# Gated-delta layer on eight cores: z's tiles in halves, VectorE's order at a group's end, and four heads of the output projection one group earlier

## Chip, cores and metric

One Trainium2 chip, 8 cores. Each core computes 64 of the 512 tokens of one layer, with all that stands before them, and no core talks to another. The metric is the device time of the slowest core in microseconds, the median over runs. Rows write PE for TensorE (PEld its weight loads), DVE for VectorE, ACT for ScalarE, POOL for GpSimd, SP for SyncE, which issues the DMAs.

## What is computed

One layer of a gated DeltaNet (16 value heads over 8 key heads, width 128, convolution of 4), then a SwiGLU FFN and a norm. Cut to what matters:

```python
proj = h @ w_in                                  # q, k, v, z, b, a
qkv = silu(causal_depthwise_conv(qkv, conv_w))
# 128-token chunks in the kernel; per head:
L = strict_lower((k * beta) @ k.T * decay)
sol = triangular_solve(L + eye, [v * beta, k * beta * exp(gc)])
v_new = u - w @ S;  o = (q * exp(g)) @ S + attn_intra @ v_new
S = S * exp(g_last) + k_dec.T @ v_new
o = rmsnorm(o) * norm_w * silu(z)
x = x + o @ w_out
x = x + (silu(h2 @ w_gate) * (h2 @ w_up)) @ w_down
out = rmsnorm(x)
```

## The kernel before

**Groups.** The work goes by 8 groups g (one key head, two value heads a = 0, 1), four chunks t of 128 tokens each. Ahead of group 0 stand the norms, the gates, q (two tiles of 512 columns) and z's first two tiles. Behind group 7 stand the end of its state chain, the rest of the output projection, and the FFN: five chunks of gate and up (11 weight tiles of 2 MB) and six tiles of down.

**One group** (`delta_rule` of each engine). Eight halves n = 0 to 7 refine the inverse: `spread_solved` (L1732) or the product with a table (L1847) writes pmat on VectorE, PE multiplies (L1097, L1104), ScalarE copies yr (L1473). Odd and even halves are the two value heads. In between run the state chain of group g-1 (`hop`; L1006, L1027, L1034 on PE; rbuf, state, `of` on VectorE), the values' convolution (L1676, va), that of the keys of group g+2 (`convolve_k` at halves 5, 6, 7) and `decayed_keys` (kdec, L1724) at half 7, ahead of `convolve_k`. Then PE transposes (L1115), waits for ScalarE's silu of kf (L1351), turns the keys of g+2 (L926), makes their products in bank 4 (L918), the residual (L1129), the values (L1138) and the refined inverse (L1147), whose readers on VectorE are fmat (L1865) and yfin (L1877). VectorE at the end of the group, before: fmat, `column_factors(g+2)`, `times_decay(g+2)` (eight times L1709, amat), `keep_own_decay`, `of`, yfin, `spread_solved(g+1)`, the copy of the last kv tile (raw, L1630), qhat.

**The fill.** PE's order is written by hand: `FILL`, `FILL_FIRST` and `FILL_LAST` say how many items stand in each step (half0, mid0, ..., window4), `fill_items(g)` which ones: an item is one of the eight k of a tile of kv, three matmuls (L854), or of z (L889), or one head of the output projection, four (L904). From the tile kv (3, 0) on, all of them go through one bank, 6 (`stream_bank`, `stream_free`): the next tile starts when VectorE has taken the last. kv weights are cast by GpSimd, half a tile at a time (whi L804, wlo L806). In group 6 the items are the two kv tiles of group 7, in group 7 heads 0 to 7; four more stand in the state chain behind it (`CHAIN_HEADS`), two behind the last `o`, and the last two behind the last transposition.

**The solve.** The 16 x 16 blocks on the diagonal are solved by GpSimd (23 instructions in four parts, L716, L719, between casts of half tiles and `mask_rows`). Its way: `times_decay(g+2)` in group g makes amat; `store_a` (L572) writes it to DRAM; `load_blocks` (L579) reads blk_a back; GpSimd's `solve(g+2)`; `store_solved` (L585); `load_packed` (L590); and `spread_solved(g+2)` at the end of group g+1.

**The queue.** SP issues every DMA in one order, each behind its waits; the lines are `load_half_wide`, `load_wide` (z and q, L598 and L593), `load_kv_tile` (L560), `load_rows` (L566) and `load_ffn` (L670). Four slots big[0] to big[3] of 2 MB hold q, z, then the output projection's tiles and then FFN tiles; late[0..2] and last[0..1] lie where the kv weights' and the chain's tiles were. `big_used` counts the tiles of big that PE has read: 2 of q, 4 of z, 4 of the output projection.

Of the kernel before, what the change touches and what calls it, by code (L numbers as in the profile page):

```python
# [30 lines left out]
P = 128  # L31
# [15 lines left out]
HALF = 4  # L47
# [33 lines left out]
FILL_LAST = dict(zip(ORDER, [1, 0] * HALVES + [0, 0, 0, 0, 0]))  # L81
# [106 lines left out]
def build(nc, x_tiles, x_own, columns, ba_cols, kv_tiles, wide_tiles, out_tiles, ffn_tiles, down_tiles, fin_w, consts, out, decay_rows,  # L188
          unsolved, solved):
    with ExitStack() as ctx:  # L190
# [179 lines left out]
        def per_token(col):  # L370
# [152 lines left out]
        down_slots = [(late[2], late_in[2], 32), (big[2], big_in[2], 80), (big[3], big_in[3], 64),  # L523
                      (last[0], last_in[0], 32), (last[1], last_in[1], 32), (big[0], big_in[0], 80)]
# [28 lines left out]
        def _(sp):  # L553
# [85 lines left out]
            load_kv_tile(5)  # L639
            sp.wait_ge(big_used, 2)  # L640
            load_wide(1, 5)
            load_kv_tile(6)

            for g in range(GROUPS - 1):
                for u in range(TILES_GROUP):
# [21 lines left out]
            def load_ffn(i):  # L667

                slot, landed, _ = ffn_slots[i]
                sp.dma_start(flat_cols(slot), ffn_tiles[i * P:(i + 1) * P, :]).then_inc(landed, 16)  # L670

            sp.wait_ge(units_used, GROUPS * UNITS_GROUP)
            for i in range(3):
                load_ffn(i)
# [3 lines left out]
            for n in range(NZ):  # L678
                if n == NZ // 2:
                    sp.wait_ge(yf_added, 2 * GROUPS)  # L680
                    sp.wait_ge(vt_done, 2 * GROUPS)
                    sp.wait_ge(kdec_done, 2 * GROUPS)
                    load_ffn(5)
                    load_ffn(6)
                sp.wait_ge(big_used, 2 + NZ + n + 1)
                load_ffn(3 + n if n < NZ // 2 else 5 + n)
# [138 lines left out]
        def _(pe):  # L825
# [55 lines left out]
            def project_z(n, k):  # L881

                st, s = STREAM.index(("z", n)), (n + 2) % SLOTS
                if k == 0:
                    stream_free(st)
                    pe.wait_ge(big_in[s], (32, 16, 32, 32)[n])
# [7 lines left out]
            def project_out(h):  # L894

                s = (h // HALF + 2) % SLOTS
                if h == 0:
                    stream_free(STREAM.index(("out", 0)))
                if h % HALF == 0:
                    pe.wait_ge(big_in[s], 32 if s == 3 else 48)  # L900
                if h % 2 == 0:
                    pe.wait_ge(ost_done, h // 2 + 1)
                for hf in range(2):
# [3 lines left out]
                                          start=(h == 0), stop=(h == HEADS - 1))  # L907
# [262 lines left out]
            ahead = list(range(len(fill_items(GROUPS - 1)), 2 * (GROUPS - 1)))  # L1170
# [410 lines left out]
        def _(dve):  # L1581
# [227 lines left out]

            def delta_rule(g):  # L1810
                is_last = g == GROUPS - 1

                ends = [(end, n) for end, (kind, n) in tile_ends(g) if kind == "kv"]
                left = [0]

                def evac_with(step):

                    while left[0] < len(ends) and ends[left[0]][0] <= items_before(g, step):
                        evac_kv(*ends[left[0]][1])
# [7 lines left out]
                def beside_level(n):  # L1827
# [7 lines left out]
                    if n == HALVES - 1:  # L1835
# [169 lines left out]
```

## Time and profile before

| | us |
|---|---|
| median of 3 runs (477.59 to 483.18) | 478.46 |
| the profiled execution | 477.02 |
| its span on core 0, the slowest | 475.2 |
| spans of cores 1 to 7 | 464.5, 467.2, 472.3, 474.6, 470.5, 473.4, 465.3 |
| PE busy on core 0 | 420.8 |
| VectorE, ScalarE, GpSimd busy | 278.5, 239.1, 228.7 |

The span runs from the first to the last instruction of a core; 1.8 us lie around it. All rows are of core 0. The table says that PE is busy for 89% of the span, which alone doesn't say what sets the end of each stage.

### The profile page before, as it was taken

How to read it: one execution, taken by the hardware profiler on the slowest of the kernel's cores; microseconds unless marked ns; L12 is line 12 of the kernel's file. 1: busy time of each engine (PE TensorE's matmuls, PEld its weight loads, DVE VectorE, ACT ScalarE, POOL GpSimd, SP SyncE). 2: the span in 40 equal slices, each digit the busy share in tenths (PEclk: the TensorE clock that was granted, in tenths of full speed). 3: DMA queues.
4: the chain of work that ended last, by engine and by line, in shares of the span. 5: the costliest groups of instructions: out<-in, count | busy, mean ns of one | idle time of the engine just before them, and what ended most of it. 6: DMA issues, size and time to landing. Idle time of an engine off the chain costs nothing.

```text
span 475.2 us, 6950 instructions; the slowest of 8 cores (464.5 to 475.2 us)
## 1 busy us (share of the span) xinstructions
PE 420.8 (89%) x2439; PEld 300.8 (63%) x2439; DVE 278.5 (59%) x563; ACT 239.1 (50%) x604; POOL 228.7 (48%) x306
## 2 busy tenths in 40 slices
PE   1899979499989899899899979989798999999996
PEld 0565646468877787678688768877675675233432
DVE  1874748655867686687687768668836563100000
ACT  2625652139637855774683784676258451021111
POOL 0662084596389459849956966985900000000000
PEclk9999997969999999999999999999999999999999
DMA  7994396952541345165052034112039759999990
GB/s 172 362 312 149 102 299 174 278 226 57 139 171 57 78 135 221 18 179 222 6 169 65 1 90 109 42 55 52 0 88 363 290 178 309 372 316 336 334 364 28
DMA packets 36227, 82.17 MB, mean 173 GB/s; under 512 B 18080, under 2 KB 27232, under 8 KB 32608
## 3 DMA queue, kind: packets, MB, share of 16 engines
q1 hardware_dynamic: 36192, 81.72, 53.6%
q8 instruction: 20, 0.33, 0.3%
q14 instruction: 15, 0.12, 0.1%
HBM read 76.70 MB, written 5.01 MB: 172 GB/s over the span
## 4 chain that ended last, share of the span: by engine, by line
PE 55%; DVE 20%; DMA 10%; ACT 7%; issue 5%; POOL 3%; SPq 1%; DVEq 0%; ACTq 0%; POOLq 0%
PE bank L854 15%; PE bank L1243 8%; PE bank L1264 4%; PE bank L1104 4%; PE bank L1097 3%; DVE kdec L1724 3%; DMA big<-in_wide_tiles 3%; DVE amat L1709 3%; PE bank L1027 3%; DVE amat L548 3%; PE bank L1129 3%; PE bank L1006 3%; PE bank L904 2%; DMA xt<-in_x_tiles 2%; DVE kf L1676 2%
## 5 line engine op out<-in xcount | busy, mean ns | idle before, releaser
L1473 ACT CAST yr<-bank 128x256 fp32r<-128x256 f32 (+1 forms) x128 | 54.7, 480 | 87.9 <-PE bank L1104 87.9
L854 PE MATMUL bank<-h_hi,wlo 128*128 128x512 f32 x192 | 84.8, 442 | 13.2 <-DVE wlo L1590 9.4
L854 PE MATMUL bank<-h_hi,whi 128*128 128x512 f32 x192 | 77.0, 401 | 0.0
L854 PE MATMUL bank<-h_lo,whi 128*128 128x512 f32 x192 | 76.5, 398 | 0.0
L804 POOL CAST whi<-wraw 128x512 fp32r<-128x512 f32 x47 | 38.9, 828 | 66.1 <-PE bank L854 37.3
L806 POOL TENSOR_TENSOR wlo<-wraw,whi 128x512 fp32r<-128x512 f32 x47 | 62.8, 1336 | 3.8
L854 PEld LDWEIGHTS bank<-h_hi,wlo 128*128 128x128 f32 x192 | 37.1, 193 | 21.1 <-issue 11.9
L1104 PE MATMUL bank<-yr,pmat 128*128 128x256 f32 (+1 forms) x256 | 42.5, 289 | 0.7 <-DVE pmat L1847 0.7
L854 PEld LDWEIGHTS bank<-h_hi,whi 128*128 128x128 f32 x192 | 36.9, 192 | 8.6
L1676 DVE SCALAR_TENSOR_TENSOR va<-raw,cols,va 128x512 f32<-128x512 f32 x48 | 38.5, 856 | 6.0 <-ACT va L1386 6.0
L854 PEld LDWEIGHTS bank<-h_lo,whi 128*128 128x128 f32 x192 | 37.4, 195 | 4.3 <-issue 0.2
L1097 PEld LDWEIGHTS bank<-pmat,yr 128*128 128x128 f32 x192 | 28.2, 196 | 17.3 <-DVE pmat L1732 7.5
L1104 PEld LDWEIGHTS bank<-yr,pmat 128*128 128x128 f32 x256 | 34.8, 194 | 3.9 <-DVE pmat L1847 2.9
L1097 PE MATMUL bank<-pmat,yr 128*128 128x128 f32 x192 | 32.3, 292 | 5.6 <-DVE pmat L1732 4.8
L1847 DVE TENSOR_TENSOR pmat<-bank,cst 128x512 fp32r<-128x512 f32 x48 | 32.4, 679 | 6.6 <-PE bank L1104 6.6
L719 POOL TENSOR_TENSOR blk_t<-blk_t 64x64 f32<-64x64 f32 (+3 forms) x56 | 30.9, 552 | 4.4
L1676 DVE SCALAR_TENSOR_TENSOR kf<-raw,cols,kf 128x512 f32<-128x512 f32 x24 | 27.0, 1125 | 9.5 <-ACT kf L1395 9.3
L716 POOL TENSOR_TENSOR blk_t<-blk_a,blk_x 64x64 f32<-64x64 f32 (+3 forms) x40 | 31.5, 796 | 2.0
L1776 DVE SCALAR_TENSOR_TENSOR rbuf<-bank,gates,vn 128x128 f32<-128x128 f32 x48 | 14.6, 346 | 30.2 <-PE bank L1006 17.8
L889 PE MATMUL bank<-big,h_own 128*64 128x256 f32 x128 | 19.7, 472 | 9.9 <-DMA big<-in_wide_tiles 9.9
L1939 DVE TENSOR_TENSOR acts<-bank,sg 128x256 f32<-128x256 f32 (+1 forms) x6 | 2.4, 402 | 44.5 <-ACT sg L1561 44.5
L1243 PE MATMUL bank<-big,h 128*64 128x512 f32 x64 | 28.3, 595 | 0.0
(224 smaller groups left out, 838.0 us busy)
## 6 DMA issues: line engine op xcount, KB each, us to landing
wraw<-in_kv_tiles SPq DMA_DIRECT2D x23, 512.0 KB, 6.2
big<-in_wide_tiles SPq DMA_DIRECT2D x5, 2048.0 KB, 17.3
late<-in_ffn_tiles SPq DMA_DIRECT2D x5, 2048.0 KB, 14.6
big<-in_out_tiles SPq DMA_DIRECT2D x4, 2048.0 KB, 8.6
big<-in_ffn_tiles SPq DMA_DIRECT2D x4, 2048.0 KB, 11.6
dcmat<-decay_rows SPq DMA_DIRECT2D x8, 512.0 KB, 5.7
unsolved<-amat SPq DMA_DIRECT2D x8, 512.0 KB, 3.5
last<-in_ffn_tiles SPq DMA_DIRECT2D x2, 2048.0 KB, 14.0
```

What stands on the lines that cost most here:

```text
L716: nc.gpsimd.tensor_tensor(tmp, wide(first, shape), wide(second, shape), ALU.mult).then_inc(solve_step, 1)
L719: nc.gpsimd.tensor_tensor(out, first, second, ALU.add).then_inc(solve_step, 1)
L804: nc.gpsimd.tensor_copy(whi[slot][:, :, :], wraw[n % RAW_RING][:, ks, :]).then_inc(hi_ready, 1)
L806: nc.gpsimd.tensor_tensor(wlo[n % RAW_RING][:, ks, :], wraw[n % RAW_RING][:, ks, :], whi[slot][:, :, :].bitcast(F32), ALU.subtract).then_i ...
L854: mm = nc.tensor.matmul(bank[stream_bank(st)][:, :], w, r[:, k, :], start=(k == 0 and j == 0), stop=(k == KD - 1 and j == 2))
L889: mm = nc.tensor.matmul(bank[stream_bank(st)][a * OWN:(a + 1) * OWN, 0:2 * P], h_own[:, k, P - OWN:P], heads[:, :, a, :], start=(k == 0), ...
L1097: mm = nc.tensor.matmul(b4[a][:, t, :], yr[:, a, t, 1, :], pmat[:, a, t, :], start=True, stop=True)
L1104: mm = nc.tensor.matmul(dst, pmat[:, a, t, :], src, start=True, stop=True)
L1243: mm = nc.tensor.matmul(bank[c % 3][j * OWN:(j + 1) * OWN, 0:width], h2[:, k % HALF, k // HALF, :], slot[:, k, cols], start=(n == 0), stop ...
L1473: op = nc.scalar.copy(yr[:, a, 2 * hf:2 * hf + 2, 0:parts, :], pair[:, :, 0:parts, :])
L1676: nc.vector.scalar_tensor_tensor(out=acc, in0=src, scalar=cw[:, g, 1 + tile, j:j + 1], in1=acc, op0=ALU.mult, op1=ALU.add).then_inc(done i ...
L1847: nc.vector.tensor_tensor(pmat[:, a, :, :], b4[a][:, :, :], over_tiles(LEVEL0 + i - 1), ALU.mult).then_inc(pm_done, 1)
```

## The change

Three parts.

1. *z in halves.* z's second tile (slot 3) and fourth tile (slot 1) are loaded in halves, spread over SP's order; kv tile 5 goes ahead of `store_solved(0)`. The first half of the fourth tile waits for q's second tile to be used, the second half stands where the whole stood.
2. *VectorE.* In half 7, `decayed_keys` goes behind `convolve_k`. At the end of a group, `spread_solved(g+1)` goes right behind `column_factors(g+2)`, and `times_decay(g+2)` with `keep_own_decay` behind qhat, to the very end.
3. *Heads 0 to 3 in group 6.* They are the first four items of group 6 and use bank 6 as a tile of their own; VectorE adds them to x1 (`add_first_heads`). Group 7 fills in six heads, 4 to 9, four more stand in the chain, none behind the last `o`. The slot of the first four heads, big[2], takes FFN tile 0 in group 6; the order of the other slots follows.

```diff
-FILL_LAST = dict(zip(ORDER, [1, 0] * HALVES + [0, 0, 0, 0, 0]))
+FILL_LAST = dict(zip(ORDER, [1, 0, 1, 0, 1, 0, 1, 0, 1, 0, 0, 0, 1, 0, 0, 0] + [0, 0, 0, 0, 0]))
...
     if g == GROUPS - 1:
-        return [("out", 0, h) for h in range(sum(FILL_LAST.values()))]
+        return [("out", 1, h) for h in range(HALF, HALF + sum(FILL_LAST.values()))]
...
-    return [(kind, n, k) for kind, n in tiles for k in range(KD)]
+    first = [("out", 0, h) for h in range(HALF)] if g == GROUPS - 2 else []
+    return first + [(kind, n, k) for kind, n in tiles for k in range(KD)]
...
-        ffn_slots = [(late[0], late_in[0], 16), (late[1], late_in[1], 16), (late[2], late_in[2], 16),
-                     (big[2], big_in[2], 64), (big[3], big_in[3], 48), (last[0], last_in[0], 16), (last[1], last_in[1], 16),
-                     (big[0], big_in[0], 64), (big[1], big_in[1], 64),
-                     (late[0], late_in[0], 32), (late[1], late_in[1], 32)]
...
+        ffn_slots = [(big[2], big_in[2], 64), (late[0], late_in[0], 16), (late[1], late_in[1], 16), (late[2], late_in[2], 16),
+                     (big[3], big_in[3], 64), (big[0], big_in[0], 64), (last[0], last_in[0], 16), (last[1], last_in[1], 16),
+                     (big[1], big_in[1], 80), (big[2], big_in[2], 80), (late[0], late_in[0], 32)]
...
             load_half_wide(2, 2, 1)
+            sp.wait_ge(x_squared, KD)
+            sp.wait_ge(h_own_ready, KD)
+            load_half_wide(3, 3, 0)
             store_a(0)
             load_blocks(0)
+            load_half_wide(3, 3, 1)
             load_rows(1)
-            sp.wait_ge(x_squared, KD)
-            sp.wait_ge(h_own_ready, KD)
-            load_wide(3, 3)
             sp.wait_ge(big_used, 1)
             load_wide(0, 4)
+            load_kv_tile(5)
+            sp.wait_ge(big_used, 2)
+            load_half_wide(1, 5, 0)
             store_solved(0)
             load_packed(0)
             store_a(1)
             load_rows(2)
             load_blocks(1)
-            load_kv_tile(5)
-            sp.wait_ge(big_used, 2)
-            load_wide(1, 5)
+            load_half_wide(1, 5, 1)
             load_kv_tile(6)
...
+                    if u == 0 and g == GROUPS - 2:
+                        sp.wait_ge(big_used, 3 + NZ)
+                        load_ffn(0)
...
             sp.wait_ge(units_used, GROUPS * UNITS_GROUP)
-            for i in range(3):
+            for i in range(1, 4):
                 load_ffn(i)
...
+            for n in range(1, 3):
+                sp.wait_ge(big_used, 3 + NZ + n)
+                load_ffn(3 + n)
+            sp.wait_ge(yf_added, 2 * GROUPS)
...
+            load_ffn(6)
+            load_ffn(7)
+            sp.wait_ge(big_used, 6 + NZ)
+            load_ffn(8)
...
+            def add_first_heads():
+
+                dve.wait_ge(tail_in, 16)
+                dve.wait_ge(big_used, 3 + NZ)
+                nc.vector.tensor_tensor(x1[:, :], bank[OUT_BANK][:, :], x1[:, :], ALU.add).then_inc(own_evac, 1)
...
-                    if n == HALVES - 1:
-                        decayed_keys(g)
                     if n == UNIT_HALF and g + 1 < GROUPS:
                         unit_plus_n(dve, nc.vector, g + 1)
                     if n in K_TAPS and g + 2 < GROUPS:
                         convolve_k(g + 2, CONV - 2 - K_TAPS.index(n))
+                    if n == HALVES - 1:
+                        decayed_keys(g)
...
                 if g + 2 < GROUPS:
                     column_factors(g + 2)
-                    times_decay(g + 2)
-                    for a in range(2):
-                        keep_own_decay(g + 2, a)
+                if not is_last:
+                    spread_solved(g + 1)
                 if g > 0:
                     hop(g - 1, "o", NT - 1)
...
-                if not is_last:
-                    spread_solved(g + 1)
                 evac_with("window4")
...
+                if g + 2 < GROUPS:
+                    times_decay(g + 2)
+                    for a in range(2):
+                        keep_own_decay(g + 2, a)
```

## Rows read from the trace of the kernel before

**Rows 1.** The page, parts 2 and 4: granted clock by slice of 11.9 us; the chain that ended last.

```profile
PEclk9999997969999999999999999999999999999999
...
PE 55%; DVE 20%; DMA 10%; ACT 7%; issue 5%; POOL 3%; SPq 1%; DVEq 0%; ACTq 0%; POOLq 0%
```

**Rows 2.** PE in group 0, in order of time: start us, us, what [idle before].

```profile
95.70 1.97 PE L889 MATMUL bank<-big,h_own 128*64 128x256 f32 x8 [6.66 <-DMA big<-in_wide_tiles]
...
99.61 2.83 PE L889 MATMUL bank<-big,h_own 128*64 128x256 f32 x12
...
103.92 1.52 PE L889 MATMUL bank<-big,h_own 128*64 128x256 f32 x12
...
114.30 0.66 PE L926 MATMUL bank<-cst,kf 128*128 128x128 f32 x4 [0.36 <-ACT kf L1351]
```

**Rows 3.** The DMA issues of SP in order of time.

```profile
122.57 0.38 SPq L572 DMA_DIRECT2D unsolved<-amat  x1
...
243.42 0.38 SPq L572 DMA_DIRECT2D unsolved<-amat  x1
...
275.01 0.46 SPq L585 DMA_DIRECT2D solved<-blk_x  x1
...
282.85 0.38 SPq L572 DMA_DIRECT2D unsolved<-amat  x1
...
321.87 0.38 SPq L572 DMA_DIRECT2D unsolved<-amat  x1
...
344.53 0.47 SPq L585 DMA_DIRECT2D solved<-blk_x  x1
...
371.25 12.43 SPq L670 DMA_DIRECT2D big<-in_ffn_tiles  x2
...
390.39 0.80 SPq L670 DMA_DIRECT2D last<-in_ffn_tiles  x2
```

**Rows 4.** VectorE at the end of group 3, in order of time.

```profile
230.46 3.35 DVE L1724 TENSOR_TENSOR kdec<-ktok,cd 128x512 f32<-128x512 f32 x2
...
241.24 2.16 DVE L1709 SCALAR_TENSOR_TENSOR amat<-bank,cc,dcmat 128x128 f32<-128x128 f32 x8
...
243.58 0.34 DVE L1807 SCALAR_TENSOR_TENSOR of<-bank,rstd,sz 128x128 f32<-128x128 f32 x1
...
245.04 1.28 DVE L1732 TENSOR_TENSOR pmat<-packed,cst 128x512 fp32r<-128x512 f32 x2
...
247.13 3.68 DVE L1676 SCALAR_TENSOR_TENSOR va<-raw,cols,va 128x512 f32<-128x512 f32 x4
```

**Rows 5.** PE at the end of group 3, in order of time.

```profile
235.66 0.66 PE L926 MATMUL bank<-cst,kf 128*128 128x128 f32 x4 [1.83 <-ACT kf L1351]
...
245.77 0.66 PE L1097 MATMUL bank<-pmat,yr 128*128 128x128 f32 x4 [0.76 <-DVE pmat L1732]
```

**Rows 6.** DMA issues by tile: KB each, median us to landing.

```profile
solved<-blk_x SPq DMA_DIRECT2D x8, 64.0 KB, 1.9
...
packed<-solved SPq DMA_DIRECT2D x8, 64.0 KB, 2.6
```

**Rows 7.** GpSimd, the start of a solve, in order of time.

```profile
252.07 0.85 POOL L734 TENSOR_SCALAR blk_a<-blk_a 64x256 f32<-64x256 f32 x1 [3.80 <-DMA blk_a<-unsolved]
```

**Rows 8.** Busy time in a stretch: PE, PEld, DVE, ACT, POOL, PEclk, DMA share, GB/s.

```profile
386.00:464.00 78.00, 76.17 (x408) 32.93 (x408) 13.01 (x37) 16.30 (x42) 0.00 (x0) 1.00 0.96 334
```

**Rows 9.** PE in group 6, in order of time.

```profile
341.00 0.70 PE L1006 MATMUL bank<-state,kf 128*128 128x256 f32 x2 [3.02 <-DVE state L1789]
```

**Rows 10.** VectorE in group 6, in order of time.

```profile
335.49 4.34 DVE L548 TENSOR_TENSOR amat<-amat,cst 128x512 f32<-128x512 f32 x2
```

**Rows 11.** The chain that ended last: start us, us, what.

```profile
303.82 1.39 PE bank L854 x6
...
373.04 1.01 PE bank L904 x4
...
454.94 15.62 PE bank L1264 x72
```

More of the change, by code:

```diff
@@ L516, in build @@
         y_done = sem("y_done")
-        ffn_slots = [(late[0], late_in[0], 16), (late[1], late_in[1], 16), (late[2], late_in[2], 16),
-                     (big[2], big_in[2], 64), (big[3], big_in[3], 48), (last[0], last_in[0], 16), (last[1], last_in[1], 16),
-                     (big[0], big_in[0], 64), (big[1], big_in[1], 64),
-                     (late[0], late_in[0], 32), (late[1], late_in[1], 32)]
-        down_slots = [(late[2], late_in[2], 32), (big[2], big_in[2], 80), (big[3], big_in[3], 64),
-                      (last[0], last_in[0], 32), (last[1], last_in[1], 32), (big[0], big_in[0], 80)]
+        ffn_slots = [(big[2], big_in[2], 64), (late[0], late_in[0], 16), (late[1], late_in[1], 16), (late[2], late_in[2], 16),
+                     (big[3], big_in[3], 64), (big[0], big_in[0], 64), (last[0], last_in[0], 16), (last[1], last_in[1], 16),
+                     (big[1], big_in[1], 80), (big[2], big_in[2], 80), (late[0], late_in[0], 32)]
+        down_slots = [(late[1], late_in[1], 32), (late[2], late_in[2], 32), (big[3], big_in[3], 80), (big[0], big_in[0], 80),
+                      (last[0], last_in[0], 32), (last[1], last_in[1], 32)]
         def flat_cols(slot):
@@ L638, in _, with load_ffn @@
             load_blocks(1)
-            load_kv_tile(5)
-            sp.wait_ge(big_used, 2)
-            load_wide(1, 5)
+            load_half_wide(1, 5, 1)
             load_kv_tile(6)
+            def load_ffn(i):
+                slot, landed, _ = ffn_slots[i]
+                sp.dma_start(flat_cols(slot), ffn_tiles[i * P:(i + 1) * P, :]).then_inc(landed, 16)
             for g in range(GROUPS - 1):
@@ L676, in _ @@
             sp.dma_start(finw[:, :], fin_w).then_inc(fin_in, 16)
[L678 to L686, printed above, removed]
+            for n in range(1, 3):
+                sp.wait_ge(big_used, 3 + NZ + n)
+                load_ffn(3 + n)
+            sp.wait_ge(yf_added, 2 * GROUPS)
+            sp.wait_ge(vt_done, 2 * GROUPS)
+            sp.wait_ge(kdec_done, 2 * GROUPS)
+            load_ffn(6)
+            load_ffn(7)
+            sp.wait_ge(big_used, 6 + NZ)
+            load_ffn(8)
             sp.wait_ge(gu_done, 1)
@@ L885, in project_z @@
                     stream_free(st)
-                    pe.wait_ge(big_in[s], (32, 16, 32, 32)[n])
+                    pe.wait_ge(big_in[s], (32, 32, 32, 48)[n])
                 heads = big[s][:, k, :].rearrange("p (g a i) -> p g a i", a=2, i=P)
@@ L896, in project_out @@
                 s = (h // HALF + 2) % SLOTS
-                if h == 0:
-                    stream_free(STREAM.index(("out", 0)))
+                if h in (0, HALF):
+                    stream_free(STREAM.index(("out", h // HALF)))
                 if h % HALF == 0:
-                    pe.wait_ge(big_in[s], 32 if s == 3 else 48)
+                    pe.wait_ge(big_in[s], 64 if s == 1 else 48)
                 if h % 2 == 0:
@@ L906, in project_out @@
                                           by_rows(big[s])[:, h % HALF, hf * COLS:(hf + 1) * COLS],
-                                          start=(h == 0), stop=(h == HEADS - 1))
+                                          start=(h in (0, HALF)), stop=(h in (HALF - 1, HEADS - 1)))
                 if h % HALF == HALF - 1:
@@ L1168, in _ @@
                 delta_rule(g)
-            ahead = list(range(len(fill_items(GROUPS - 1)), 2 * (GROUPS - 1)))
+            ahead = list(range(HALF + len(fill_items(GROUPS - 1)), 2 * (GROUPS - 1)))
             g = GROUPS - 1
@@ L1808, in hop @@
                                                    op0=ALU.mult, op1=ALU.mult).then_inc(of_made, 1)
+            def add_first_heads():
+                dve.wait_ge(tail_in, 16)
+                dve.wait_ge(big_used, 3 + NZ)
+                nc.vector.tensor_tensor(x1[:, :], bank[OUT_BANK][:, :], x1[:, :], ALU.add).then_inc(own_evac, 1)
             def delta_rule(g):
                 is_last = g == GROUPS - 1
-                ends = [(end, n) for end, (kind, n) in tile_ends(g) if kind == "kv"]
+                ends = [(end, kind, n) for end, (kind, n) in tile_ends(g) if kind == "kv" or (kind, n) == ("out", 0)]
                 left = [0]
@@ L1818, in evac_with @@
                     while left[0] < len(ends) and ends[left[0]][0] <= items_before(g, step):
-                        evac_kv(*ends[left[0]][1])
+                        _, kind, n = ends[left[0]]
+                        if kind == "kv":
+                            evac_kv(*n)
+                        else:
+                            add_first_heads()
                         left[0] += 1
```

3 lines of the change are left out of this document (removed).

## The prediction

> **What bounds the kernel now.** I read the chain that ended last and the granted clock first, then the waits. PE carries 55% of the chain, VectorE 20%, and the clock falls to 1.2 GHz only around three places [rows 1]. The slowest core is the one whose PE waits longest for a z tile, so the early stage decides the spread over the cores. Three stretches matter.
>
> *Group 0.* PE stands 6.66 us for z's fourth tile; twelve of its matmuls then take 2.83 us where the next twelve take 1.52, at half the clock; the keys of group 2 are turned at 114.30 [rows 2].
>
> *Groups 1 to 5.* They repeat every 39.4 us (the store of the decayed matrix: 243.42, then 282.85) [rows 3]. PE has almost no gap: 1.83 us for kf's silu, which comes late because VectorE does kdec (3.35 us beside GpSimd) ahead of convolve_k, and 0.76 us for pmat [rows 4, 5]. Beside PE runs a second loop, which today has room: unsolved stored, blk_a loaded, GpSimd solves, solved stored, packed loaded, spread_solved. From the store at 243.42 to `solved` at 275.01 are 31.6 us [rows 3], then 1.9 + 2.6 us of DMA [rows 6]: packed lands 36.1 us after the store. The spread of that group starts at 284.5 (39.4 after 245.04 [rows 4]), some 5 us after it has landed. GpSimd waits for blk_a before its solve (3.80 us, until 252.07 [rows 7]) and is then busy to the end.
>
> *Tail.* From 386 to 464 the DMA is busy at 0.96, at 334 GB/s, and PE has 76.2 of 78 us [rows 8]; the output projection's spare heads lie in group 7 and the chain.
>
> **Part by part. z in halves and tile 5 ahead.** The first half of z's fourth tile goes out as soon as q's second tile is used (about 61), the second where the whole tile goes today; kv tile 5 no longer stands ahead of it. That takes 1.5 MB out of the way, 4.7 us at the 334 GB/s of [rows 8], and the landing comes before the next out tile shares the queues: 6 us sooner as I take it. z's second tile, whose first half goes behind q's traffic, no longer makes PE wait. A wait of 0 to 3 stays; I take 1, a gain of 5.7. Of the half-clock stretch (from 95.7 to less than 103.9 [rows 2], so under 4 to regain) I take 1.8, as VectorE's convolve_q and convolve_k become the bound there. Keys of group 2 are turned 7.5 us sooner (bounds 3 and 10). The first solve is little moved: its blocks are issued in the same place, rows(1) perhaps 2 us later, and VectorE is then 0.4 late.
>
> **kdec behind convolve_k.** Silu comes 3.35 us sooner, so the 1.83 us of PE's wait go in the groups with a g + 2 [rows 5]. If nothing else is late that is 9 us over five groups. Kdec itself has slack, as its readers are in the next group.
>
> **spread_solved first, times_decay last.** PE's next start gains up to 0.6 us per group. But the change ties the second loop. times_decay releases the store; today it stands ahead of `of`, yfin and the spread, afterwards behind all of them. VectorE works in order: spread_solved(g+1) waits for packed, and everything behind it waits too. Behind packed's landing come the spread, `of` and yfin, raw and qhat, then times_decay. By start times that is 1.46 (243.58 to 245.04) + 2.09 (245.04 to 247.13) + 2.16 = 5.71 us [rows 4]. The loop then closes upon itself: landing, 5.7, store, 36.1, next landing. A period of 41.8 us, against 39.4 today. That PE could do 38 no longer helps. On SP, rows(g+3), one kv tile and the blocks stand behind the store and move with it; of these only the blocks are waited for today (by GpSimd, 3.80 us [rows 7]).
>
> Can the 36.1 shrink? Bounds: group 7's solve, which has one half tile fewer and no mask between its parts, takes 22.7 us from store (321.87) to `solved` (344.53) [rows 3]. With the DMAs and the 5.7 that would be a period of 32.9, so that PE's own 38 (39.4 less 1.83, plus the 0.4 by which VectorE's state copy then comes late in the next group) is the lower end. The upper end is today's 36.1 or a little more. What lies between is how often GpSimd and VectorE hold each other up: the two kdec take 3.35 here beside GpSimd [rows 4], where two like products (pmat) take 1.28. The solve now starts 11.6 us behind the group's first matmul and not 6.3 (245.77 to 252.07 [rows 5, 7]), past the two late taps of va, and its last part lies where VectorE stands waiting. I take 1.1 off, nearer to today's: 35.0, a period of 40.7.
>
> The same sum by a page: the Trainium skill, SBUF — State Buffer, Who interferes with whom, states that a VectorE instruction with two SBUF inputs and a GpSimd instruction that reads SBUF exclude each other for their whole length. By it the last part of the solve, beside which VectorE would stand idle, runs at its bare length, and the sum by it is rival A's, a period near 39.4.
>
> The sum to group 6: the store at the end of group 0 is today at 122.57 [rows 3]. PE is 7.5 sooner, but the store goes behind 3.6 us of VectorE's other work and another 2.3 or so in which it waits for PE's last tile: 121.0. Five periods of 40.7: 324.5, where 321.87 stands today. Group 6's first matmul then comes 3.0 us ahead of this store (spread, `of`, yfin and the unit cast, 2.75 after the landing), today 2.35 behind it: 321.5 instead of 324.2, **-2.7 us**. The gain of group 0 is mostly paid out again at 1.3 us per group.
>
> **Heads 0 to 3 in group 6.** Today unit_plus_n takes 4.34 us here, PE stands 3.02 and then loses some 1.7 at half clock [rows 9, 10]. Afterwards the solve's large product falls elsewhere: -4.7. Against it: four heads at 1.01 where an item of kv is 0.69 [rows 11] (+1.3), PE waiting for VectorE's add_first_heads before the bank can be used, 1.9 us (the add is behind va's taps, pmat and the state), and one kv item between the residual and the values (+0.7). **-0.8** (between -4 and +4). On SP the wait for big_used 7 stands before store_solved(7), which is issued 15 us later: nothing.
>
> **Group 7** has six heads instead of eight, and none behind the last `o`: a head is 1.01 us [rows 11]. The head of half 7 is on PE's path (1.0), that of half 5 half (0.5), the last two cover ScalarE's norm (0.25): **-1.75**.
>
> **The FFN tiles.** Tile 0 lands in group 6, in idle queues; tiles 1 to 3 leave some 6 us later than today, as the last kv tile ends later; then big[3] is asked for at 371 and not at 383.7, but tiles 5 to 7 leave at about 393, where today two leave at 390.4 [rows 3] and the third when head 11 is done. About 11.5 tiles are left then, at 334 GB/s [rows 8] 72 us: until 467, where the last is read at 468.7 (PE's last down matmuls end at 470.6 [rows 11], and its tile has 8 of the 72). Nearly no slack: **+0.5** (0 to 3).
>
> Sum: -2.7 - 0.8 - 1.75 + 0.5 = -4.75 on the profiled execution's 477.02: 472.3. The median of the runs is 1.4 above that execution, so 473.7.
>
> **Rivals.** (A) *The solve loop is shorter than I take it, and PE bounds again.* For it: in today's kernel GpSimd is stretched by VectorE and in group 7 it is far faster. Against it: store to solved is 31 to 32 us in nearly every group. At a period of 39.4, five groups are 6.5 us less: 467; at 38.6, 463. From 41.8 to 39.4 it needs 2.4 of GpSimd's 23 us.
> (B) *The loop stays as long as today or grows, and this change loses.* One mechanism: packed's landing, with VectorE waiting in front of yfin. At 41.8 the sum is 5.5 us higher: 479. Where one of the loop's DMAs is slow, it is lost at once and nothing takes it up; with the clock falling in PE's gap of some 3 us at each boundary (it fell after one of 3.02 [rows 9]) 481 to 486. It decides from a period of 41.65, where the 4.75 us are used up.
> (C) *z is still late*, since the small packets of rows(2) and blocks(1) hold the queues and the second half lands only 2 us sooner: PE waits 4 or 5 and the clock falls again; 478.
>
> **How the numbers follow.** Forecast (period 40.2 to 41.3) 0.45; A 0.27; B 0.22; C 0.06. Range: A's upper half to B's middle, 465 to 482. A measurement of this kernel tells 2% (9.6 us) from no change: faster by more (below 468.9) is most of A, 0.25; slower by more (above 488) only B's worst, 0.05; within 0.70.
>
> **What would show it.** L889's DMA waits near 1 us and no 1.2 GHz before 110. The wait of DVE's L1732 on `packed<-solved` 2 to 4 us in each of groups 1 to 5: if it is near zero, A; the store-to-store distance 40 to 41.5. L926 no longer waits for silu. In group 6 one PE wait on add_first_heads of 1 to 3 us. No PE wait for an FFN or down tile above 1 us. Wrong if the period is below 39.4, or if the spread finds packed landed.

## The result and the profile after

The changed kernel takes 506.9 us (median of 4 runs, 501.5 to 518.4) against 478.6 before: the ratio is 1.0458, 95% interval 1.0302 to 1.0613. Forecast were 473.7, 465 to 482. All medians in this document are of all runs, while the ratios and their intervals leave out the executions in which the cores of one die ran longer at a lower clock or which were over 1.5% above the fastest, so that of these four 501.5 and 501.9 remain. In the profiled execution after the change (511.9 us) core 0 is by far the longest (510.1 us, the next core 495.1). The rows of after are therefore of core 5, the shortest, whose span is 483.4 us, 13 more than its 470.5 before; what the other cores lose beyond that is taken up further down.

The page, which is of core 0, parts 2 and 4: granted clock by slice, and the shares of the chain that ended last.

```profile
PEclk9999989989988998997989799889995999599999
...
PE 35%; DMA 25%; POOL 20%; DVE 12%; issue 5%; ACT 2%; SPq 0%; DVEq 0%; POOLq 0%; ACTq 0%
```

In [rows 1] PE had 55% of the chain and GpSimd 3%. Now GpSimd and the DMAs have 45% together on core 0 (PE 41%, GpSimd 17%, DMA 16% on core 5): the chain leaves PE and runs round the solve. One such round on core 5, the chain from the store of amat at 253.11 to the next (start us, us, what):

```profile
253.11 3.40 DMA unsolved<-amat
256.53 5.92 DMA blk_a<-unsolved
...
262.53 0.85 POOL blk_a L740
...
277.23 0.56 POOL whi L810
...
277.86 1.60 POOL wlo L812
...
279.60 2.79 PE bank L860 x6
282.38 1.30 PE bank L1121 x8
...
285.72 1.80 PE bank L1135 x16
287.55 0.69 DVE fmat L1881
...
290.72 0.68 DVE pmat L1738
291.40 0.26 DVE of L1813
291.66 1.13 DVE yfin L1892 x2
...
293.65 2.08 DVE amat L1715 x8
295.75 3.52 DMA unsolved<-amat
```

Read it as a circle. The period is 42.64 us, and PE is in it not because its work is long but because it waits for **wlo**, the half tile of kv weights that GpSimd casts between the two 8 x 8 products of its solve. PE's waits in the same round:

```profile
270.31 0.50 PE L860 MATMUL bank<-h_hi,wlo 128*128 128x512 f32 x1 [1.93 <-POOL wlo L812]
276.46 0.66 PE L1110 MATMUL bank<-yr,pmat 128*128 128x128 f32 x4 [1.34 <-DVE pmat L1863]
279.60 0.65 PE L860 MATMUL bank<-h_hi,wlo 128*128 128x512 f32 x1 [1.88 <-POOL wlo L812]
```

Both halves of a tile come late, and that in every group (the waits; us in total, times, longest):

```profile
PE bank L860 <- POOL wlo L812: 17.0, 10, 1.9
```

The windows of that round (busy time of PE, PEld, DVE, ACT, POOL; PEclk; DMA share; GB/s) show what follows:

```profile
270.00:279.00 9.00, 6.07 (x36) 4.54 (x36) 6.40 (x9) 7.39 (x20) 8.60 (x10) 1.00 0.00 0
279.00:283.50 4.50, 3.90 (x14) 3.26 (x15) 2.92 (x2) 0.42 (x2) 4.26 (x6) 0.62 0.00 0
283.50:296.00 12.50, 12.15 (x84) 10.80 (x82) 9.04 (x24) 11.50 (x35) 7.30 (x8) 1.00 0.21 54
```

Behind the third wait the granted clock is 0.62 on average, most of these 4.5 us at 1.2 GHz. VectorE at the end of the group, and the GpSimd cast beside its spread:

```profile
287.55 0.69 DVE L1881 SCALAR_TENSOR_TENSOR fmat<-bank,cst 128x512 fp32r<-128x512 f32 x1 [0.20 <-PE bank L1135]
...
288.96 1.29 POOL L812 TENSOR_TENSOR wlo<-wraw,whi 128x512 fp32r<-128x512 f32 x1
...
289.02 2.38 DVE L1738 TENSOR_TENSOR pmat<-packed,cst 128x512 fp32r<-128x512 f32 x2
...
293.38 0.27 DVE L1906 TENSOR_TENSOR qhat<-qhat,qs 128x128 f32<-128x128 f32 x1
293.58 2.15 DVE L1715 SCALAR_TENSOR_TENSOR amat<-bank,cc,dcmat 128x128 f32<-128x128 f32 x8
```

The spread starts when the column factors are done and shows no wait for a DMA: packed, issued at 285.34 with a median of 2.3 to land, was there some 1.4 us ahead. The loop that I had forecast, over packed, exists but isn't the one that ends last here. It does end last in one of core 5's five rounds (a wait for packed of 0.61 us) and in two of core 0's (2.98 and 0.39 us). The stores and the landings (SP):

```profile
253.11 0.38 SPq L572 DMA_DIRECT2D unsolved<-amat  x1
...
283.37 0.47 SPq L585 DMA_DIRECT2D solved<-blk_x  x1
285.34 0.38 SPq L590 DMA_DIRECT2D packed<-solved  x1
...
295.75 0.38 SPq L572 DMA_DIRECT2D unsolved<-amat  x1
```

The way from the store to `solved` is shorter than in [rows 3] (30.3 us, was 31.6), and the period longer. Group 0 and group 6:

```profile
96.52 0.66 PE L1103 MATMUL bank<-pmat,yr 128*128 128x128 f32 x4 [3.09 <-DVE pmat L1863]
102.35 1.11 PE L1110 MATMUL bank<-yr,pmat 128*128 128x128 f32 x4 [3.28 <-DVE pmat L1863]
110.30 0.66 PE L932 MATMUL bank<-cst,kf 128*128 128x128 f32 x4 [0.24 <-ACT kf L1357]
...
343.04 0.50 PE L860 MATMUL bank<-h_hi,wlo 128*128 128x512 f32 x1 [0.86 <-DVE x L1820]
```

z makes PE wait nowhere any more ([rows 2] had 6.66 us), but VectorE's pmat does, 6.4 us in two places, and the granted clock is 0.79 from 102 to 110 us. In group 6 the wait for add_first_heads is 0.86.

### The profile page after: what moved, and what is told of

It is laid out like the page before. It is cut to its first block, busy times and chain, and to the rows that moved or that the text cites. A ratio compares the mean times of both kernels' runs of the same rounds, so it can differ in the third digit from the quotient of the medians.

```text
span 510.1 us, 6954 instructions; the slowest of 8 cores (483.4 to 510.1 us)
## 1 busy us (share of the span) xinstructions
PE 434.0 (85%) x2439; PEld 312.0 (61%) x2439; DVE 279.3 (55%) x564; ACT 240.4 (47%) x604; POOL 210.2 (41%) x306
## 4 chain that ended last, share of the span: by engine, by line
PE 35%; DMA 25%; POOL 20%; DVE 12%; issue 5%; ACT 2%; SPq 0%; DVEq 0%; POOLq 0%; ACTq 0%
DMA blk_a<-unsolved 8%; PE bank L1249 8%; PE bank L860 7%; POOL blk_t L722 6%; DMA unsolved<-amat 6%; DMA packed<-solved 4%; PE bank L1270 4%; POOL blk_t L725 4%; DMA dcmat<-decay_rows 3%; POOL wlo L812 3%; DVE amat L1715 3%; PE bank L910 3%; POOL dcmat L541 2%; DVE qacc L1753 2%; PE bank L1135 2%
## 5 line engine op out<-in xcount | busy, mean ns | idle before, releaser
L860 PE MATMUL bank<-h_hi,wlo 128*128 128x512 f32 x192 | 88.3, 460 | 35.2 <-POOL wlo L812 24.9
L860 PE MATMUL bank<-h_hi,whi 128*128 128x512 f32 x192 | 80.9, 422 | 0.0
L860 PE MATMUL bank<-h_lo,whi 128*128 128x512 f32 x192 | 80.1, 417 | 0.0
L810 POOL CAST whi<-wraw 128x512 fp32r<-128x512 f32 x47 | 29.7, 631 | 53.6 <-PE bank L860 27.9
L740 POOL TENSOR_SCALAR blk_a<-blk_a 64x256 f32<-64x256 f32 x8 | 6.8, 845 | 96.9 <-DMA blk_a<-unsolved 96.9
L860 PEld LDWEIGHTS bank<-h_hi,whi 128*128 128x128 f32 x192 | 39.0, 203 | 9.4
L860 PEld LDWEIGHTS bank<-h_lo,whi 128*128 128x128 f32 x192 | 39.5, 206 | 4.8 <-issue 0.2
L1682 DVE SCALAR_TENSOR_TENSOR va<-raw,cols,va 128x512 f32<-128x512 f32 x48 | 33.1, 743 | 3.2 <-ACT va L1392 3.2
L1863 DVE TENSOR_TENSOR pmat<-bank,cst 128x512 fp32r<-128x512 f32 x48 | 32.5, 680 | 0.0
L1881 DVE SCALAR_TENSOR_TENSOR fmat<-bank,cst 128x512 fp32r<-128x512 f32 x16 | 11.1, 691 | 33.4 <-PE bank L1135 33.4
L722 POOL TENSOR_TENSOR blk_t<-blk_a,blk_x 64x64 f32<-64x64 f32 (+3 forms) x40 | 28.4, 718 | 2.0
```

Source lines behind the costliest of these rows:

```text
L722: nc.gpsimd.tensor_tensor(tmp, wide(first, shape), wide(second, shape), ALU.mult).then_inc(solve_step, 1)
L810: nc.gpsimd.tensor_copy(whi[slot][:, :, :], wraw[n % RAW_RING][:, ks, :]).then_inc(hi_ready, 1)
L860: mm = nc.tensor.matmul(bank[stream_bank(st)][:, :], w, r[:, k, :], start=(k == 0 and j == 0), stop=(k == KD - 1 and j == 2))
L1682: nc.vector.scalar_tensor_tensor(out=acc, in0=src, scalar=cw[:, g, 1 + tile, j:j + 1], in1=acc, op0=ALU.mult, op1=ALU.add).then_inc(done i ...
L1863: nc.vector.tensor_tensor(pmat[:, a, :, :], b4[a][:, :, :], over_tiles(LEVEL0 + i - 1), ALU.mult).then_inc(pm_done, 1)
```

## The experiments

The period is (last store of amat less the one at the end of group 0) / 5, and both it and that store are the median of the eight cores of one profile, worked out from SP's rows.

| kernel | us, median | ratio, 95% | period | store, end of group 0 |
|---|---|---|---|---|
| before | 478.6 | | 39.7 | 119.6 |
| the change | 506.9 | 1.0458 (1.0302 to 1.0613) | 43.1 | 125.4 |
| 1 change, old end | 481.2 | 1.0086 (1.0047 to 1.0126) | 40.7 | 120.1 |
| 2 before + new end | 507.1 | 1.0595 (1.0564 to 1.0627) | 43.6 | 126.4 |
| 3 change, decay behind spread | 494.3 | 1.0319 (1.0283 to 1.0355) | 42.5 | 121.6 |
| 4 change, decay then early spread | 488.0 | 1.0102 (1.0049 to 1.0155) | 40.4 | 120.1 |
| 5 change, spread old, decay last | 498.6 | 1.0364 (1.0311 to 1.0418) | 43.1 | 126.5 |
| 6 change, casts first | 503.9 | none | 42.2 | 126.4 |
| 7 before + new end, casts first | 501.7 | 1.0447 (1.0396 to 1.0498) | 43.1 | 129.1 |
| 8 change, small solve | 488.4 | 1.0104 (1.0022 to 1.0186) | 39.5 | 120.9 |
| 9 before + kdec | 482.4 | 1.0012 (0.9974 to 1.0050) | 39.5 | 122.1 |
| 10 before + casts first | 483.1 | 1.0018 (0.9975 to 1.0062) | 39.9 | 122.7 |
| 11 before + kdec, casts first | 477.7 | 0.9935 (0.9903 to 0.9966) | 39.4 | 121.4 |
| 12 before + z | 482.7 | 1.0006 (0.9966 to 1.0046) | 40.5 | 120.6 |
| 13 before + heads | 480.4 | 0.9990 (0.9952 to 1.0029) | 39.7 | 119.2 |
| 14 change, old end, casts first | 478.6 | 0.9966 (0.9931 to 1.0001) | 39.5 | 118.8 |
| 15 before + kdec, casts first, heads | 478.1 | 0.9954 (0.9920 to 0.9987) | 39.4 | 121.3 |

The ratios are to the kernel before on the same chip, whose median was between 478.7 and 480.7. Those of the change and of run 8 rest on two runs each. "Casts first" means that GpSimd casts the next half tile before part 2 of its solve, "kdec" that `decayed_keys` goes behind `convolve_k`, "new end" and "old end" name VectorE's order at the end of a group.

### 1, 2: the order at the group's end, taken away and alone

```diff
                 if g + 2 < GROUPS:
                     column_factors(g + 2)
-                if not is_last:
-                    spread_solved(g + 1)
+                    times_decay(g + 2)
...
+                if not is_last:
+                    spread_solved(g + 1)
                 evac_with("window4")
...
-                if g + 2 < GROUPS:
-                    times_decay(g + 2)
```

> The changed kernel with VectorE's order at the group's end as before: times_decay and keep_own_decay right behind column_factors, the spread behind yfin. z in halves, kdec behind convolve_k and the heads in group 6 stay. Theory T (the order ties the store of amat to the end of the group and so closes a loop): stores come every 37.5 to 39.4 us again, GpSimd has its solve done well ahead, and the time falls from 507 to between 462 and 474. Rival G (the loss is made in group 0 and by the moved heads and transfers, and the clock falls with it): it stays above 490.

Run 2 makes the opposite edit in the kernel before.

> The kernel before with only VectorE's order at the group's end as in the change. Theory T: stores every 42 to 43.5 us instead of 39.4, in the profile PE waits for wlo and the clock falls behind it; five periods cost 13 to 20 us and the last stage gives nothing back: 492 to 505. Rival G: 476 to 484, as the order alone costs nothing.

The order alone costs 5.95%, as much as the whole change or more (4.58%, interval 3.02 to 6.13). So the rest of the change isn't where the loss comes from. Both runs missed their numbers. Run 2 took 507.1 at a period of 43.6, where 492 to 505 and 42 to 43.5 were expected. For run 1 I had written 462 to 474 and it took 481, slower than the kernel before. Its core 5 shows where, in group 3:

```profile
227.45 0.66 PE L1110 MATMUL bank<-yr,pmat 128*128 128x128 f32 x4 [1.36 <-DVE pmat L1863]
...
230.59 0.76 PE L860 MATMUL bank<-h_hi,wlo 128*128 128x512 f32 x1 [1.89 <-POOL wlo L812]
```

PE waits for the half tile here too, with the old order. That led to theory H: the loop through the cast (store, blocks, solve, cast, PE, residual, fmat, `times_decay`, store) was already as long as the period in the kernel before. There the cast ended 27.2 us after the store on core 5, PE stood 0.32 us for it, and the silu's 1.8 us came right behind:

```profile
265.42 0.47 PE L854 MATMUL bank<-h_hi,wlo 128*128 128x512 f32 x1 [0.32 <-POOL wlo L806]
...
269.73 0.66 PE L926 MATMUL bank<-cst,kf 128*128 128x128 f32 x4 [1.80 <-ACT kf L1351]
```

### 3, 4, 5: which half of the order costs

Run 3 puts `times_decay` right behind the spread; run 4 ahead of it, with the spread still ahead of `of` and yfin; run 5 leaves it last and puts the spread back behind yfin. `keep_own_decay` always moves with `times_decay`.

```diff
                     column_factors(g + 2)
+                    times_decay(g + 2)      # run 4
                 if not is_last:
                     spread_solved(g + 1)    # run 5: behind yfin
+                if g + 2 < GROUPS:
+                    times_decay(g + 2)      # run 3
...
-                if g + 2 < GROUPS:
-                    times_decay(g + 2)      # runs 3 and 4
```

> The changed kernel with times_decay and keep_own_decay right behind the spread, ahead of of, yfin, raw and qhat. The store then leaves some 2.2 us sooner behind the landing of packed (4.35 us of VectorE's work leave the loop, the 2.16 of times_decay stay), while yfin comes 2.3 later. Theory T, whichever way the loop closes: a period shorter by about 2.2 us, 40.4, so 490 to 499. Rival (PE's own work sets the period, the store only follows it): yfin 2.3 us later makes the period longer or leaves it, 506 or more.

> The changed kernel with times_decay and keep_own_decay back behind column_factors, and the spread right behind them, still ahead of of and yfin. It splits the new order: the early spread stays, the late store goes. Theory D (the late place of times_decay is the whole loss): as the changed kernel with the old end, 481, the stores 39 to 42 us apart. Rival E (VectorE's wait for packed in the early spread, ahead of of and yfin, costs by itself): above 486, with of and yfin waiting behind a spread that waits for packed.

> The changed kernel with the spread back behind yfin and times_decay still last. The other half of the split. Theory D: as the changed kernel, 500 to 510, a period of 42 to 44, the first link PE's wait for the half tile (wlo). Rival E: under 492.

With the store early (4) the loss is 1.0%, as with the old end (0.9%): the early spread costs nothing that these intervals tell apart. The times by themselves don't settle it, since the runs behind the ratio go from 481.6 to 488.6 and rival E began at 486. With the store last and the spread in its old place (5) it is 3.6%, and the period 43.1 is the change's. In between (3) it is 3.2%: the time fell to 494.3 as theory T said, though the mean period fell by 0.6 and not by 2.2, and 3.8 of the gain lie in group 0's store. So D holds: the loss comes from the late place of `times_decay`. Run 5 ended 1.4 us under D's 500.

### 6, 7: the link over the cast taken away

```diff
                     if g + 2 < GROUPS:
                         mask_rows(pool, nc.gpsimd, g + 2)
-                    solve(g + 1, 2)
...
                 elif m > 9 and part == 5:
+                    solve(g + 1, 2)
                     solve(g + 1, 3)
```

> The changed kernel with GpSimd's order changed alone: the second part of the solve for 8 x 8 (solve part 2) goes behind the cast of the next half tile instead of ahead of it. That half tile is ready some 4 us sooner, solved and packed come no sooner and perhaps as late as now (the same work lies ahead of them). Theory T1 (the loop closes through the half tile that waits behind the solve: PE waits for wlo, the clock falls, fmat and the end of the group are late): PE's wait for wlo and for pmat near it goes, the group's end comes 1 to 3 us sooner where the packed matrix lets it; period 41 to 42, 495 to 503. Theory T2 (it closes through the landing of packed alone): period unchanged at 42.6, 504 to 510.

> The kernel before with VectorE's new order at the group's end and solve part 2 behind the cast of the next half tile. The same question as in the changed kernel with that order of casts, without z, kdec and heads. Theory T, two links nearly as long: without the cast's link the loop closes over packed at 40.9 to 41.6 instead of 42.6 to 44, the spread now waits for packed; 494 to 501 (507 without the casts' order). If the cast were the only link: under 490. If packed were the only one: 505 or more.

Run 6's times lie too far apart for a ratio (489.7 to 507.4), and it is read from its profile alone; core 4, whose five periods are 41.1, 40.9, 40.9, 41.6 and 41.5:

```profile
195.10 0.69 DVE L1882 SCALAR_TENSOR_TENSOR fmat<-bank,cst 128x512 fp32r<-128x512 f32 x1 [0.20 <-PE bank L1136]
...
199.54 2.40 DVE L1739 TENSOR_TENSOR pmat<-packed,cst 128x512 fp32r<-128x512 f32 x2 [1.76 <-DMA packed<-solved]
```

Now fmat is done 30.2 us after the store instead of 35.1, and VectorE stands before the spread for packed: the second link, the one that I had forecast, with a period of 40.9 where I had said 40.7. PE stands for half tiles here too (0.96 and 1.50 us), but not in front of the residual, and the granted clock stays at 1.00 through this round. Core 4 is among the quickest; the median period is 42.2. The loop has two links 1 to 2 us apart; taking the longer one away gives only that. Run 7, with an interval, agrees in its sign: 1.0447 for 1.0595. But at 501.7 it lies just past theory T's 494 to 501, and its period of 43.1 is above the 40.9 to 41.6 expected. There kdec still stands ahead of `convolve_k`, and on core 3, at 202.27, PE waits 1.92 us for the silu; how much of the excess that makes isn't shown.

### 8: the solve shortened, nothing else

```diff
-                    product(coefs, known, 0, [8, 8, 8])
...
+                    few = blk_t[:, 0:8]
+                    nc.gpsimd.tensor_tensor(few, blk_a[:, 0:8], blk_x[:, 0:8], ALU.mult).then_inc(solve_step, 1)
+                    for n in range(3):
+                        after(first + 1 + n)
+                        added(few, few, blk_a[:, 0:8])
```

> The changed kernel with the two 8 x 8 products of GpSimd's solve (parts 2 and 3, some 4.0 and 3.8 us) left out and eight small operations of some 0.25 us in their place, so the lower left quarter of each 16 x 16 inverse isn't computed; all else, the new order too, stays. Theory T (the store goes late and the way from it through GpSimd closes the loop, over the half tile's cast and over packed): the cast comes 3 us and packed 5.8 us sooner after the store, PE's 1.9 us wait for wlo near the group's end goes, period 39.5 to 40.8, 484 to 494. Rival D (the new order costs directly, on VectorE and PE, whatever GpSimd does): 500 or more with a period above 42.

This kernel leaves out a quarter of each small inverse, so it shows a time and not a usable layer. The ratio is 1.0104, no more than with the old order (run 1, 1.0086), and the period 39.5 with VectorE's new order untouched. On core 5 the residual starts 28.4 us after the store instead of 32.5, and the store follows 38.6 behind the last in the first two rounds, 39.3 to 41.1 in the others (SP):

```profile
117.46 0.38 SPq L572 DMA_DIRECT2D unsolved<-amat  x1
156.05 0.38 SPq L572 DMA_DIRECT2D unsolved<-amat  x1
194.70 0.38 SPq L572 DMA_DIRECT2D unsolved<-amat  x1
```

This is the plainest of the runs: the late store costs about 1% when GpSimd's way is 5 us shorter (store to `solved` 25.4 us in the median, 30.4 in the changed kernel), so most of the loss passes through GpSimd. Group 0's store is 4.5 us sooner too, so GpSimd has a share in its delay.

### 9, 10, 11: was the cast a bound before the change?

Run 9 is the kernel before with this edit, run 10 with that of runs 6 and 7, run 11 with both.

```diff
-                    if n == HALVES - 1:
-                        decayed_keys(g)
...
                         convolve_k(g + 2, CONV - 2 - K_TAPS.index(n))
+                    if n == HALVES - 1:
+                        decayed_keys(g)
```

> The kernel before with only decayed_keys put behind convolve_k. My prediction's view (PE's 1.8 us wait for kf's silu goes in five groups and nothing takes its place): stores every 37.6 to 38.0 us, time 469 to 472. Theory H (in the kernel before, the half tile that GpSimd casts between the parts of its solve comes 0.3 us after PE wants it; store, blocks, solve, that cast, PE, residual, fmat, times_decay, store is already a loop as long as the period): without the silu stall the loop itself gets 1.8 shorter, so 37.7 too, but PE now stands at the cast wherever GpSimd is slower by a little, the clock falls there, and periods of 38.9 and of 41 to 43 alternate as in the kernel with the old end: 478 to 486.

> The kernel before with only GpSimd's solve part 2 behind the cast of the next half tile. Theory H says that in the kernel before two paths end within 0.3 us of each other, PE's way over kf's silu (1.8 us of waiting) and the cast. Taking away only the second leaves the first: 0.997 to 1.003, periods 39.4 to 40, with the silu wait still there. If the cast alone set the period, 0.985 to 0.993.

> The kernel before with decayed_keys behind convolve_k and, on GpSimd, solve part 2 behind the cast of the next half tile. Theory H: the cast comes some 4 us sooner after the store, PE doesn't stand at it, solved comes as late as today, which the old end leaves room for (5 us): every period 37.6 to 38.2, 468 to 473, under the kernel before by 1 to 2% and under kdec alone. Rival (the cast was no link of the loop in the kernel before, something else sets the 39.4): no faster than kdec alone.

Each edit alone gives nothing, both together 0.65%, with intervals that don't touch kdec's own. That is what two tied paths look like, PE's way over the silu and GpSimd's over the cast. But the gain is below the 1 to 2% that I had written, and kdec alone isn't told from no change. Nor does the cast explain where kdec's 1.8 us per group went: theory H had PE stand at the cast in run 9, and on cores 0, 3, 4 and 5 it stands there two or three times for 0.3 us, but five times at the spread's pmat, 5 to 8 us in all. In run 9, core 4, the good groups take 37.9 and 38.9 us (37.6 to 38.0 was my view), and the ones between them 41.3 and 40.8. VectorE's spread in a long one and in a short one:

```profile
195.33 2.15 DVE L1732 TENSOR_TENSOR pmat<-packed,cst 128x512 fp32r<-128x512 f32 x2
...
236.62 1.28 DVE L1732 TENSOR_TENSOR pmat<-packed,cst 128x512 fp32r<-128x512 f32 x2
```

and the cast beside each, on GpSimd:

```profile
194.37 0.61 POOL L804 CAST whi<-wraw 128x512 fp32r<-128x512 f32 x1 [1.63 <-PE bank L854]
195.06 1.27 POOL L806 TENSOR_TENSOR wlo<-wraw,whi 128x512 fp32r<-128x512 f32 x1
...
236.61 1.76 POOL L804 CAST whi<-wraw 128x512 fp32r<-128x512 f32 x1 [2.60 <-PE bank L854]
```

In the long round the cast began ahead and the spread is stretched. In the short one the two begin within 0.01 us and the cast is; what decides such a tie isn't shown. When the spread loses, PE waits 2.33 us for it instead of 0.77, and its matmuls then go from 0.40 to 0.63 us:

```profile
196.93 0.66 PE L1097 MATMUL bank<-pmat,yr 128*128 128x128 f32 x4 [2.33 <-DVE pmat L1732]
...
199.10 0.63 PE L854 MATMUL bank<-h_hi,wlo 128*128 128x512 f32 x1
```

On this core the two meet in the wrong order in every other group. That this is what takes kdec's gain is read from these rows; no run tests it.

### 12, 13: z and the heads alone

Run 12 is the kernel before with the change's part 1, run 13 with its part 3, each with the counts that its slots need:

```diff
+            load_half_wide(3, 3, 0)
             store_a(0)
             load_blocks(0)
+            load_half_wide(3, 3, 1)
             load_rows(1)
...
-            load_wide(3, 3)
...
-    return [(kind, n, k) for kind, n in tiles for k in range(KD)]
+    first = [("out", 0, h) for h in range(HALF)] if g == GROUPS - 2 else []
+    return first + [(kind, n, k) for kind, n in tiles for k in range(KD)]
```

> The kernel before with only the transfers changed: z's second and fourth tile in halves, tile 5 and the first half ahead of solved. My prediction's view: PE's 5 to 7 us wait for z's fourth tile goes and the store at the end of group 0 leaves 5.7 us sooner or more: 471 to 474. Theory V (VectorE then is the bound of group 0: PE waits for pmat there, 5 to 8 us in sum, with the clock at half behind it, as in the changed kernel): the store at the end of group 0 leaves at 118 to 122 as before, 476 to 481.

> The kernel before with only the first four heads of the output projection in group 6 and what follows from it (add_first_heads, the slots and the order of the FFN tiles). My prediction's sum for these steps is -0.8 - 1.75 + 0.5 = -2: 475 to 478. Rival (the FFN tiles come too late, or PE waits for add_first_heads): 480 or more, with a PE wait for an FFN tile or for the bank of over 1 us in the profile.

z alone gives nothing. PE's waits from 60 to 125 us in the kernel before (core 0) were `big<-in_wide_tiles`, 9.9 us; in run 12, core 0, the same stretch (total, times, longest):

```profile
PE bank L880 <- ACT sz L1339: 5.7, 1, 5.7
PE bank L1106 <- DVE pmat L1849: 3.9, 1, 3.9
PE bank L1099 <- DVE pmat L1734: 1.9, 1, 1.9
PE bank L891 <- DMA big<-in_wide_tiles: 0.8, 1, 0.8
```

Of the transfer's wait 0.8 us is left, and 11.5 us of waits for ScalarE and VectorE stand in its place. The heads' expected 2 us lie inside the interval; nothing shows a late FFN tile (the longest wait of PE in the stretch is 1.4, for `of`).

### 14, 15: a version that beats both?

Run 14 joins the edits of runs 1 and 6 in the changed kernel; run 15 those of runs 9, 10 and 13 in the kernel before.

> The changed kernel with VectorE's old end and with GpSimd's solve part 2 behind the cast of the next half tile: z in halves, kdec behind convolve_k and the heads in group 6 stay. If the parts add, the 0.65% of kdec and the casts come on top of nothing from z and the heads: 474 to 479, against 481 without the casts' order.

> The kernel before with kdec behind convolve_k, solve part 2 behind the cast of the next half tile, and the heads in group 6 with their slots. If the heads are worth the 1 to 2 us of my sum, 0.990 to 0.994 of the kernel before; if they give nothing, 0.993 to 0.997.

Both beat the changed kernel by far; 15 beats the kernel before by 0.5% and 14 reaches its time. Run 11 has the lowest ratio, 477.7 against 480.7 on its chip, though the intervals of 11, 14 and 15 overlap; z and the heads add nothing that was seen. Run 14 against run 1 (0.9966 for 1.0086) is once more the price of the cast's place, 1.2%.

## Why the prediction was wrong

**The loop.** The mechanism named was right (a late `times_decay` closes a loop over the solve), and so was one of its lengths: store to landing 34.5 us on core 5 (30.3 + 2.0 + 2.3), taken as 35.0. The step that failed is in the first part, "beside PE runs a second loop, which today has room". I read the room at packed, where it is 5 us, and never followed GpSimd's other product: its queue is in order, so the half tiles behind the solve's parts move with blk_a as well, and their reader is PE, a few us ahead of the residual. There was no room there: PE already stood 0.32 us for the cast, and only the 1.80 us that it then stood for the silu could have hidden a later one. That failed step shows in the sum as one term. Behind the landing I had 5.71 us to the next store; it is 8.1, since the spread starts 1.4 later than the landing (fmat is late, as PE stood at the cast and ran at half clock) and takes 2.38 instead of 1.28. The mean period on core 5 is 42.8 instead of 40.7, five times: 10.5 us.

How much of that is length, and how much is what PE's wait sets off? Core 5 before, PE's wait at 265.42 above and then:

```profile
273.80 0.69 DVE L1865 SCALAR_TENSOR_TENSOR fmat<-bank,cst 128x512 fp32r<-128x512 f32 x1 [0.20 <-PE bank L1129]
...
277.50 0.38 SPq L572 DMA_DIRECT2D unsolved<-amat  x1
```

From the wait's end to fmat's end are 9.1 us, 7.3 without the silu's 1.80, and 3.0 more to the store; the late place puts `of`, yfin, the spread, raw and qhat in between, 3.55 us there (277.66 to 281.21). With the 26.5 us from the store to the wait's end after the change that is 40.3 us, my estimate from these rows, and the link over packed at its measured length is 34.5 + 5.71 = 40.2. So the two links tie at about the period that I forecast. The other 2.3 us of the round's 42.64 are PE's matmuls behind the wait, partly at half clock (8.6 us to fmat's end instead of 7.3), and the spread held up by the cast (1.1). Run 6's round, with the clock at 1.00 and a spread of 2.40, takes 40.9.

**Rival B** was this kernel's fate by its sign, not by its place: I gave it 0.22, at packed's landing, with 479 to 486. Its sentence that a slow DMA in the loop "is lost at once and nothing takes it up" did hold. The sign that I had named for rival A, a spread that finds packed landed, was seen while the period grew: it can't tell a short loop from one that another link holds. In a run of 501.9 us the cores' spans go from 478.8 to 500.1, before from 464.5 to 475.2. Core 0 of the profiled execution has periods of 44.2 to 47.4, with the solve up to 13.1 us behind the store (9.4 on core 5). A time that counts the slowest of eight pays for this, and I had priced the loop on one core of the kernel before. This is the larger part of the miss: core 5 ends at 483.4 + 1.8 = 485.2 us, 11.5 above the forecast, and from there to 501.5, the fastest run, are another 16 us that no term of the sum stood for.

**Group 0.** z's wait went, as forecast and further (0 instead of 1 us). The 5.7 us weren't gained: VectorE and ScalarE were as late as the transfer. The keys were turned at 110.30 on core 5, where 106.8 was forecast, and the store stood at 124.31, 3.3 us late, so on this core the late keys account for it. In the median of the cores it stood at 125.4 and not at 121.0, 4.4 us late.

**kdec.** The silu wait went in most groups, but it was no gain of 1.8 (run 9).

**The rest.** From the last store to the end I had 146.0 us of span (472.3 - 1.8 - 324.5); core 5 has 145.1, core 3 146.9. The wait on add_first_heads was 0.86 (1.9 taken), no FFN tile was late. Groups 6 and 7 and the tail came out as added up; run 13 tests the heads' terms together and shows no gain, and no run tests them singly. One reading of the first part doesn't hold, though it doesn't enter the sum: the core that waits longest for z isn't the slowest (core 4 stood 11.3 us, core 0 9.9).

**The sum** on core 5: last store 338.35 instead of 324.5, 13.9 late, of which 3.3 in group 0 and 10.5 in the five periods.

**The spread.** It takes 2.38 us behind GpSimd's cast of 288.96 (1.29 long) and 1.28 where nothing holds it up [rows 4]. That agrees with the Trainium skill, SBUF — State Buffer, Who interferes with whom: such a pair excludes each other. I had used this for the solve (it did get shorter, 20.8 us from its start to `solved`, 22.9 before on core 5) and not for the instruction that the change moved into the loop.

What stays open: why the DMAs of unsolved and blk_a are 2 to 4 us slower on some cores, and how much of group 0's 4 us is GpSimd's and how much VectorE's.

## What to carry to other kernels

Before you call a loop loose, follow every product of an in-order engine to its reader, not only the one that closes the loop by name: the room is the smallest of them, here none and not 5 us. Count also what a new wait sets off behind it, here 2.3 us of a 42.6 us round. Where two paths end together, an edit to one may measure nothing and both must be tried in one kernel. Work that releases a round trip over other engines and DMAs goes first in its queue, and a loop without slack is priced on the slowest of the cores.

## What the hardware showed that was not expected

PE stood 1.93 us at 270.31 in the round above and the granted clock stayed at 1.00 until 279; after 1.34 at 276.46 and 1.88 at 279.60 it was 0.62. In run 9 the matmuls went from 0.40 to 0.63 us after a single wait of 2.33. The order in which a VectorE product and a GpSimd cast begin, within 1 us of each other, moved about 1 us from one engine to the other; the groups of run 9 in which the spread was the late one were 2 to 3 us longer.
